# Moving the v and u products of the second block behind in2, with own-weight buffers taken in another order

### What is the reference?

```python
proj = jnp.einsum("bsd,de->bse", h, w_in)
q, k_c, v_c, k_s, v_s, k_w, v_w, gate_logits, u, v = jnp.split(proj, points, axis=-1)
kc = compress_tokens(heads_kv(k_c), cmp_pos_k, cmp_w1_k, cmp_w2_k)
vc = compress_tokens(heads_kv(v_c), cmp_pos_v, cmp_w1_v, cmp_w2_v)
...                                   # three attention branches: compressed, selected, window
z_u = jax.nn.gelu(u)
z_v = layer_norm(jax.nn.gelu(v), gmlp_ln_g, gmlp_ln_b)
sv = jnp.einsum("gts,bnsgd->bntgd", w_s, zv) + gmlp_b_s.T[None, None, :, :, None]
gm = (z_u.reshape(...) * sv).reshape(B, S, GMLP_WIDTH)
mixed = jnp.concatenate([nsa_out, gm.astype(h.dtype)], axis=-1)
return jnp.einsum("bse,ed->bsd", mixed, w_out)
...                                   # then: h + norm(mix), and a SwiGLU feed-forward part
```

### What was edited?

The steps ov and ou leave the place between in2's chunks (31.5) and go behind its second chunk (63.5), among transposes of own attention weights and of the window's keys, some of which move there from OWN_REST; ln_a and the mean square behind it follow them. FIRST_LATE, the first item that takes a late buffer, goes from 13 to 9, so that items 9 to 14 take the late buffers and items 15 to 22 those of items 2 to 9. The squares of the layer norm go to another place in memory, and ln_a waits until in2's last product is through.

```diff
-FIRST_LATE = 13
+FIRST_LATE = 9
...
-    31.5: [("ov",), ("ou", 0), ("oqt",), ("ou", 1)],
+    31.5: [("oqt",)],
...
-    63: [("so", "slc", 2), ("ln_a",), ("so", "slc", 3), ("ms", "ln")],
-    63.5: [("hidden", 0), ("hidden", 1), ("hidden", 2), ("ln_b",)],
+    63: [("so", "slc", 2), ("so", "slc", 3)],
+    63.5: [("ov",), ("to", "slc", 0), ("qt", "win", 0), ("ou", 0), ("to", "slc", 1), ("ln_a",), ("ou", 1), ("ms", "ln"), ("hidden", 0), ("hidden", 1),
+           ("qt", "win", 1), ("hidden", 2), ("ln_b",)],
...
 OWN_REST = [
-    ("to", "slc", 0), ("qt", "win", 0), ("to", "slc", 1), ("hidden", 3), ("qt", "win", 1), ("oo", "slc", 0), ("qt", "win", 2),
+    ("oo", "slc", 0), ("hidden", 3), ("qt", "win", 2),
...
-        ln_sq = at("ln_sq", 151, [512])
+        ln_sq = at("ln_sq", 54, [512])
...
                 elif what == "ln_a":
 
                     dve.wait_ge(sc_out, nth["ov",] + 1)
+                    dve.wait_ge(w_used, n_slots)
```

### What does the profiler show before the change?

The page is one execution under the profiler, slowest core; times in us unless marked ns, Lnnn a source line. Parts: engine busy times, 40 slices in busy tenths (PEclk is TensorE's granted clock), DMA queues, the critical chain, the costliest instruction groups (busy, mean ns, idle before and its releaser), DMA issues.

```text
span 523.5 us, 7421 instructions; the slowest of 8 cores (512.4 to 523.5 us)
## 1 busy us (share of the span) xinstructions
PE 492.9 (94%) x2800; PEld 369.6 (71%) x2800; DVE 237.5 (45%) x538; ACT 201.2 (38%) x390; POOL 181.7 (35%) x221
## 2 busy tenths in 40 slices
PE   8989989999998899999999999999998988999994
PEld 7769757788766677787878888898677675533331
DVE  1677724534245327878747554061355555300001
ACT  3744244414253116664466642138522532210000
POOL 3869651445422134274532275346130130000000
PEclk9989988999999899999999999999999978999999
DMA  8742888032220020111204809986785899999992
GB/s 220 215 122 85 165 223 175 1 121 80 82 80 2 0 81 21 61 38 43 81 1 149 231 1 332 322 320 167 272 320 160 205 328 402 334 299 310 344 336 105
DMA packets 38094, 89.46 MB, mean 171 GB/s; under 512 B 9077, under 2 KB 19866, under 8 KB 32684
## 3 DMA queue, kind: packets, MB, share of 16 engines
q1 hardware_dynamic: 37236, 86.82, 52.8%
q10 hardware_dynamic: 600, 1.39, 1.0%
q0 software_dynamic: 224, 0.79, 0.5%
HBM read 86.58 MB, written 4.50 MB: 174 GB/s over the span
## 4 chain that ended last, share of the span: by engine, by line
PE 75%; DMA 10%; DVE 8%; issue 3%; ACT 2%; SPq 1%; DVEq 0%; ACTq 0%
PE psum L1266 41%; PE psum L1756 5%; DMA own_weights<-in_own_weights_dram 5%; PE psum L1484 5%; PE psum L1442 3%; PE psum L1461 3%; DMA RAW<-in_w_in_dram 2%; PE psum L1412 2%; PE psum L1513 2%; DMA decay_scratch<-fox_c 2%; PE psum L1719 1%; PE psum L1566 1%; PE psum L1341 1%; PE psum L1781 1%; PE psum L1594 1%
## 5 line engine op out<-in xcount | busy, mean ns | idle before, releaser
L1266 PE MATMUL psum<-WR,XT 128*128 128x512 f32 (+2 forms) x1140 | 271.3, 385 | 0.3 <-POOL WR L2579 0.3
L1266 PEld LDWEIGHTS psum<-WR,XT 128*128 128x128 f32 x1140 | 199.9, 190 | 33.0 <-issue 0.9
L2579 POOL TENSOR_TENSOR WR<-RAW,WR 128x256 fp32r<-128x256 f32 (+2 forms) x192 | 147.8, 798 | 181.4 <-ACT WR L1820 181.3
L1820 ACT ACTIVATE WR<-RAW 128x512 fp32r<-128x512 f32 (+2 forms) x96 | 54.4, 588 | 56.1 <-PE psum L1266 27.2
L2612 POOL TENSOR_TENSOR own_st<-own_st,st 128x1 f32<-128x1 f32 (+1 forms) x5 | 2.9, 579 | 119.0 <-DVE own_st L2159 94.9
L1756 PE MATMUL psum<-own_weights,X 128*64 128x512 f32 (+1 forms) x192 | 38.8, 559 | 0.1
L1933 ACT ACTIVATE prob<-prob,st 128x256 f32<-128x256 f32 (+3 forms) x48 | 23.3, 525 | 35.4 <-DVE st L2310 30.4
L2612 POOL TENSOR_TENSOR st<-st 128x8 f32<-128x8 f32 (+1 forms) x14 | 23.7, 1696 | 29.7 <-DVE st L2235 26.4
L1484 PEld LDWEIGHTS psum<-ones_up,probT 128*128 128x128 f32 x216 | 29.2, 197 | 5.1 <-ACT probT L961 1.7
L1484 PE MATMUL psum<-ones_up,probT 128*128 128x128 f32 x216 | 30.2, 282 | 2.4 <-DVE R L2336 1.9
L1756 PEld LDWEIGHTS psum<-own_weights,X 128*64 128x64 f32 x192 | 13.4, 137 | 22.8 <-issue 22.5
(11 more groups left out here) (280 smaller groups left out, 636.0 us busy)
## 6 DMA issues: line engine op xcount, KB each, us to landing
own_weights<-in_own_weights_dram SPq DMA_DIRECT2D x41, 1024.0 KB, 11.3
RAW<-in_w_in_dram SPq DMA_DIRECT2D x7, 1024.0 KB, 5.1
RAW<-in_w_in_dram SPq DMA_DIRECT2D x13, 512.0 KB, 4.8
own_weights<-in_own_weights_dram SPq DMA_DIRECT2D x8, 768.0 KB, 15.9
RAW<-in_w_out_dram SPq DMA_DIRECT2D x4, 1024.0 KB, 5.1
RAW<-in_w_in_dram SPq DMA_DIRECT2D x4, 768.0 KB, 8.7
x_T_raw<-in_x_T_dram SPq DMA_DIRECT2D x8, 256.0 KB, 9.2
x_and_h<-in_x_dram SPq DMA_DIRECT2D x1, 2048.0 KB, 8.9
```

What stands on the lines that cost most here:

```text
L1266: last = pe.matmul(outp, stationary(x), moving(y), start=start and n == 0, stop=stop and n == 2)
L1820: act.activation(WR[:, s % RING, 0, 0:w], RAW[:, g % 2, q, 0:w], ACT.Copy).then_inc(w_hi, 1)
L2579: last = pool.tensor_tensor(WR[:, s % RING, 1, lo:hi], RAW[:, g % 2, q, lo:hi], WR[:, s % RING, 0, lo:hi].bitcast(F32), ALU.subtract)
```

### How fast was the old version?

| | us |
|---|---|
| median of 3 runs | 539.47 |
| lowest and highest run | 525.17, 540.31 |
| profiled execution, its own time | 525.63 |
| span of its slowest core (4) | 523.5 |
| spans of the 8 cores | 512.4 to 523.5 |
| PE busy in the span | 492.9 (94%) |
| DVE, ACT, POOL busy | 237.5, 201.2, 181.7 |
| HBM read | 86.58 MB |

### What did the forecast say?

TensorE's order up to the feed-forward part, then from in2's end the own-weight stream, bound the kernel. Starting 10.5 us sooner with about 11.5 us more to carry moves the end about +1 us: from 525.63 to 526 us, range 518 to 540.

### Faster or slower?

The kernel now needs 1.5% more time.

The changed kernel is slower: 544.8 us median of 10 runs (533.15 to 547.93) against 540.24 us (525.17 to 546.1) for the kernel before. The ratio of the comparable runs is 1.0151, with a 95% interval of 1.0107 to 1.0194, or about 8 us.

What follows compares the result with a forecast made beforehand.

Steps and rivals of the forecast that it cites:

- the two terms: End of the kernel: the stream starts 10.5 us sooner and has about 11.5 us more to carry, moving the end about +1 us.
- the transfers and not TensorE set the end: From 411.7 us on: DMA engines are full (shares 1.01 and 1.00), so an earlier feed-forward part does not reach the end.
- four items come to stand behind the end of in2: Own-weight stream: four 1 MiB items now come after in2, 4.2 MB at 366 GB/s, 11.5 us.
- in2 ends 10.5 us sooner: End of in2: v and u products move away, bank waits and layer-norm steps about cancel, so roughly 10.5 us sooner.
- the 10.63 us of the moved products: Between in2's two chunks: the v and u products take 6.87, 1.88 and 1.88 us of TensorE.
- 1.7 us of waiting for the first chunk's banks: Start of in2's second chunk: it waits some 1.7 us for the first chunk's banks, estimated from busy times.
- the layer-norm steps that leave the second chunk: End of in2's second chunk: these steps leave it and return about as much as the 1.7 us bank wait.
- ScalarE's 6.03 us and VectorE's 4.21 us: Between in2's chunks: busy times of both engines, taken as emptying the first chunk's banks during the v and u products.
- the idle stretches behind in2 give back 3 to 6 us: Behind in2: TensorE idles 2.07 of 11.3 and 2.40 of 17 us; filled, these give 3 to 6 us.
- The way to slower: Second chunk starves at banks and transposes, in2 ends only 6 us sooner, four items cost 14 us: 533 us.

### Why was the prediction wrong?

Main cause: the changed kernel loses about 8 us (ratio 1.0151) since the stream of own weights, which ends the kernel, has four 1 MiB items more to carry behind the end of in2 (the product for the keys and values of all tokens), and in2 ends only 5 us sooner. The prediction had this mechanism and set the two terms, 11.5 us more to carry and in2 ending 10.5 us sooner, 1 us apart; measured, 12.7 and 5.1 us, they are 7.6 us apart.

- That the transfers and not TensorE set the end was right. With the new order of buffers put alone into the kernel before, the last product comes 122.8 us behind the end of in2, and in the changed kernel 122.7 us, though the feed-forward part begins 9.2 us later there, counted the same way (medians). With half of the feed-forward bytes left out, the feed-forward products take 59.7 us on every core, and the last product ends at 150.5 us behind the first query product after the change and at 149.9 us before it (medians): 0.6 us apart, where the full kernels are 7.5 us apart (160.8 and 153.3). TensorE's order is not free, though: on the cores of the kernel before whose clock held, the last product then ended at 146.4 us, 4.1 us sooner than after the change, which the waits for weights hide in the full kernel.
- That four items come to stand behind the end of in2 was right; their price of 11.5 us was a little small. The queue issues five items by then instead of nine, and 6.6 MB are in instead of 10.7 MB. With FIRST_LATE 9 put alone into the kernel before, the last product ends 12.7 us later. That is 4.2 MB at 330 GB/s; the prediction took 366 GB/s from the stretch that moved most, while the feed-forward part moves 312 to 329 GB/s. The Trainium skill, page "DMA: Bandwidth & Descriptors", section "Bandwidth", gives about 358 GB/s as the share of one core when both cores of a memory domain stream. The trace agrees in so far as no stretch of 46 us or more exceeds it (277 to 329 GB/s); the 17 us at 366 GB/s are above it, and no rate to plan with.
- That in2 ends 10.5 us sooner is the step that failed. It ends 43.2 us behind the first query product before and 37.3 to 38.3 us after, 5.1 us sooner in the median. The prediction took the 10.63 us of the moved products, less 1.7 us of waiting for the first chunk's banks (where TensorE leaves its sums), had about as much given back by the layer-norm steps that leave the second chunk, and counted no fall of the clock there. On core 4 in2 ends 4.9 us sooner, and the 5.7 us that are missing from the 10.63 went three ways. TensorE waited 2.0 us between the chunks for the banks. The second chunk's first six products then took 3.1 us up to the first transposes instead of 1.2, with waits of 0.19 and 1.40 us among them; so the two together cost 3.9 us, where the prediction had 1.7. And behind these waits TensorE ran a spell at half clock: four transposes took 1.11 us instead of 0.60, nine products 3.23 us instead of 1.83, and two rounds of them 6.8 us from start to start instead of 4.9, which is 1.9 us more. The layer-norm steps gave back nothing, as in the kernel before VectorE began them only at 407.96 us, 1.1 us behind the end of in2.

  The prediction also read ScalarE's 6.03 us and VectorE's 4.21 us as the emptying of the banks. The copies fill only 2.6 and 2.7 us of them, and they come behind the table load for the gates' exponential (1.28 us on ScalarE). In the kernel before, the v and u products kept TensorE at work, and at full clock, through that load and these copies.
- That the idle stretches behind in2 give back 3 to 6 us, so that the feed-forward part begins sooner, was wrong, but without weight for the end. On the core whose page was read, the clock had fallen to 0.88 and 0.80 there; four of eight cores of the kernel before had kept theirs. On those, the end of in2 and the first gate and up product lay 43.5 us apart; after, 52.7 us on all. Of the 10.63 us moved in, 9.2 us were simply added, and the feed-forward part begins at 90.0 to 91.0 us instead of 86.7 us.
- The way to slower that the prediction named, in2 ending only 6 us sooner and the four items costing 14 us, for 533 us, is nearly what came: 5.1 and 12.7 us, and 533.15 and 533.58 us in the two comparable runs. Both of its terms were about 1 us too large, which cancels in the sum.

The two terms close the sum: 12.7 us for the four items less 5.1 us for the earlier end of in2 are 7.6 us, and the medians moved by 7.5 us.

The two parts of the change belong together. With the steps moved and the buffers in the old order the kernel took 549.21 us where the whole change took 533.61 and the kernel before 526.69: an item that waits for v's buffer then holds back all others in the queue. With the buffers alone it took 535.22 and 536.64 us. How much of the 5.4 us lost on in2's end (5.1 us won of 10.5) can be had back is settled in part. Moving the product for the gates and its exponential into the second chunk left the waits there (1.64 and 1.38 us) and brought the end of in2 from 38.1 to 37.0 us in the median, and to 35.5 us on the one core whose clock held throughout. Why the clock held on that core and fell on the others, with the same waits, stays open.

### What carries over to other kernels?

When a stream of weights ends a kernel, count what it has carried by the moment from which it runs without pause, and price a change of the order by bytes that cross that moment and by how far the moment itself moves. A block of work that stands between two stages is worth only what the next stage could do without it: look at which copies and exponentials it covers before counting its whole length as gained. And read a stretch on more than the slowest core: here half of the cores lacked the clock fall that the page showed.

### What did the runs show of the hardware?

- Waits of 1.98, 0.19 and 1.40 us on TensorE at the start of in2's second chunk were followed by a spell at half clock: on core 4 of the changed kernel a granted clock of 0.88 over the 28.09 us of that chunk, and 0.88 to 0.94 on all eight cores, where it was 1.00 over 24.3 us on all eight before (its levels are 1.2 and 2.4 GHz). With the gates moved, waits of 1.64 and 1.38 us left the clock whole behind them on core 4 (nine products in 1.81 us) and not on core 5 (3.23 us).
- The kernel before lost the clock in another place: over the first 43.4 us behind the end of in2 the granted clock was 1.00 on four cores and 0.69 to 0.92 on the other four, where the first gate and up product came 2.7 to 10.1 us later.
- Transfers of different use share the order of one queue. In the run with the steps moved and the buffers in the old order, small loads for the mixing of v were issued 15.5 us behind the end of in2 and landed up to 23.43 us after their issue, behind 1 MiB items; in the changed kernel g_mix, the last of them, landed at most 8.0 us after its issue.
